# Four layers on one core: the order of the last products of each pair, postponed convolutions and turnings, and a residual on GpSimd

## The edit

At the last step of the last pair of each layer, the products go in the order P1, P6, P2, P5, P3, P7, P4 (elsewhere P1, P2, P3, P7, P5, P6, P4 as before), and VectorE waits for each as it takes it. The first residual piece no longer stands between the takes but in step 1 of the next pair. In layers 2 and 3 the last two convolutions of the up product are done in steps 2 and 4 of the down product, with GpSimd's order of work fitted to it. For the last pair's first tile in layers 2 and 3, GpSimd multiplies by the gate and adds the residual. Layer 1 loads and multiplies the second 128 columns ahead of the first, so the first product done sets its tile free at once, and turns tile 5 ahead of the steps' product. Layer 2 turns tiles 2 and 3 one part earlier. The hooks that turn halves of tiles in the down product of layers 1 and 2 begin a step earlier. In layer 3 ScalarE's part of turning tile 5 moves from the end of layer 2 into the heads of the mixer.

```diff
@@ -257,7 +257,7 @@
         def down_tokens_summed(L, i):
-            return 4 * (down_slots_before(L) + i + 1)
+            return 4 * (down_slots_before(L) + (L == 3) + i + 1)
@@ -271,6 +271,17 @@
+
+        DOWN_ORDER = ["P1", "P2", "P3", "P7", "P5", "P6", "P4"]
+        DOWN_END = ["P1", "P6", "P2", "P5", "P3", "P7", "P4"]
+        def down_order(L, q):
+            return DOWN_END if q == tiles_of(L)[0] // 2 - 1 else DOWN_ORDER
+        def down_place(L, q, name):
+            return [p for p in down_order(L, q) if p not in ("P3", "P4")].index(name) + 1
@@ -378,7 +389,7 @@
                         b0 = 2 * SSM_DI + g * SSM_N
-                        for c0, n in ((b0, 128), (b0 + 512, 128), (SSM_DI + g * 512, 512), (g * 512, 512)):
+                        for c0, n in ((b0 + 512 * (g == 0), 128), (b0 + 512 * (g > 0), 128), (SSM_DI + g * 512, 512), (g * 512, 512)):
@@ -1226,7 +1237,7 @@
                         hooks.update({(1, 1 + 2 * i + h): partial(turn_half, N, 4 + i, h) for i in range(2) for h in range(2)})
-                    at = {0: 8, 1: 11, 2: 7}[L]
+                    at = {0: 8, 1: 10, 2: 6}[L]
@@ -1253,20 +1264,21 @@
                             return mm(bank(banks[name]), a, b, start=s == 0, stop=last)
-                        def done(m):
-                            if last:
-                                m.then_inc(S("down_products_done"), 1)
...
-                        done(product("P1", a11, b11))
-                        done(product("P2", a12, b21))
-                        used(product("P3", s4, b22))
-                        pe.wait_ge(S("down_weights_summed"), down_weights_summed(L, i))
-                        done(product("P7", s3, t3))
-                        done(product("P5", s1, t1))
-                        done(product("P6", s2, t2))
-                        product("P4", a22, t4).then_inc(S("down_slots_done"), 1)
+                        operands = {"P1": (a11, b11), "P2": (a12, b21), "P3": (s4, b22), "P7": (s3, t3), "P5": (s1, t1), "P6": (s2, t2), "P4": (a22, t4)}
+                        summed = False
+                        for name in down_order(L, q) if last else DOWN_ORDER:
+                            if name in ("P7", "P5", "P6", "P4") and not summed:
+                                pe.wait_ge(S("down_weights_summed"), down_weights_summed(L, i))
+                                summed = True
+                            m = product(name, *operands[name])
+                            if name == "P3":
+                                used(m)
+                            elif name == "P4":
+                                m.then_inc(S("down_slots_done"), 1)
+                            elif last:
+                                m.then_inc(S("down_products_done"), 1)
@@ -1439,7 +1451,7 @@
                 early_tile(2, "m", t0, f, {0: lambda: outputs_begun(1), 1: lambda: outputs_taken(1)}, 3, *CTX_FIRST,
-                           {(0, 0): lambda: outputs_taken(1), (2, 0): lambda: turn_tokens(2, "m", 2), (2, 1): lambda: turn_tokens(2, "m", 3)})
+                           {(0, 0): lambda: outputs_taken(1), (1, 1): lambda: turn_tokens(2, "m", 2), (2, 0): lambda: turn_tokens(2, "m", 3)})
@@ -1706,26 +1718,27 @@
                     else:
-                        wb = ring(weights(t0), 8, 128)
+                        xb, xc = place(cv) * 1024, place(cv) * 1024
+                        wc = ring(weights(t0), 8, 128)
+                        pe.wait_ge(S("down_products_taken"), 7 * (tiles_of(0)[0] // 2 - 1) + 1)
+                        seen(1, "m", 3)
+                        for k in range(KD):
+                            m = mm(PS[:, xc:xc + LAT], wc[:, k, :], UT[:, k, 0:LAT], start=k == 0, stop=k == KD - 1)
+                        used(m)
+                        wb = ring(weights(t0 + 1), 8, 128)
                         outputs_begun(0)
-                        xb = place(cv) * 1024
-                        seen(1, "m", 3)
...
-                        wc = ring(weights(t0 + 1), 8, 128)
-                        x = place(cv) * 1024
-                        for k in range(KD):
-                            mm(PS[:, x:x + LAT], wc[:, k, :], UT[:, k, 0:LAT], start=k == 0, stop=k == KD - 1)
                         turn_tokens(1, "m", 4, b=4)
+                        turn_tokens(1, "m", 5, b=4)
...
-                        turn_tokens(1, "m", 5, b=4)
...
-                        mb.then_inc(wused, 2)
+                        used(mb)
@@ -2477,7 +2490,7 @@
                     for n in range(6):
-                        ready(cv, t0 + n if n < 2 else t0 + 2 if n == 5 else None)
+                        ready(cv, t0 + (n if g else 1) if n < 2 else t0 + 2 if n == 5 else None)
@@ -2634,7 +2647,7 @@
                 dve.wait_ge(S("down_weights_summed"), down_weights_summed(L, i))
-            def paired_down(L):
+            def paired_down(L, last_channels):
@@ -2647,20 +2660,21 @@
                     dve.wait_ge(S("down_products_taken"), taken["n"])
-                def combined(q, early):
+                def combined(q):
...
-                    dve.wait_ge(S("down_products_done"), 5 * g + 2)
+                    dve.wait_ge(S("down_products_done"), 5 * g + down_place(L, q, "P2"))
                     take(V.tensor_tensor(y1, y2, b("P2"), ALU.add))
-                    early()
-                    dve.wait_ge(S("down_products_done"), 5 * g + 5)
+                    dve.wait_ge(S("down_products_done"), 5 * g + down_place(L, q, "P6"))
                     take(V.tensor_tensor(y2, y2, b("P6"), ALU.add))
+                    dve.wait_ge(S("down_products_done"), 5 * g + down_place(L, q, "P5"))
...
+                    dve.wait_ge(S("down_products_done"), 5 * g + down_place(L, q, "P7"))
@@ -2676,7 +2690,7 @@
                         if h:
-                            post("f_residual_ready")
+                            post("f_residual_ready", 2 if q == pairs_ - 1 else 1)
@@ -2689,17 +2703,25 @@
                     if L == 0:
-                        return {2: [partial(added, q, 0, 1)], 3: [partial(added, q, 1, 0)], 4: [partial(added, q, 1, 1)],
+                        return {1: [partial(added, q, 0, 0)], 2: [partial(added, q, 0, 1)], 3: [partial(added, q, 1, 0)], 4: [partial(added, q, 1, 1)],
...
-                        return {2: [partial(added, q, 0, 1)], 3: [partial(added, q, 1, 0)], 4: [partial(norm, L, "f", a)],
+                        return {1: [partial(added, q, 0, 0)], 2: [partial(added, q, 0, 1)], 3: [partial(added, q, 1, 0)], 4: [partial(norm, L, "f", a)],
...
-                    return {2: [partial(added, q, 0, 1), partial(added, q, 1, 0)], 3: [partial(added, q, 1, 1)],
+                    return {1: [partial(added, q, 0, 0), partial(added, q, 0, 1)], 2: [partial(added, q, 1, 0)], 3: [partial(added, q, 1, 1)],
                             5: [partial(last, a)], 6: [partial(last, b)]}
+                def all_channels():
+                    last_channels(1)
+                    post("hidden_ready")
+                    post("conv_vectors_used")
                 work = {}
+                if L >= 2:
+                    work[0, 2], work[0, 4] = [partial(last_channels, 0)], [all_channels]
@@ -2713,10 +2735,11 @@
                     if s == steps - 1:
-                        combined(q, partial(added, q, 0, 0))
+                        combined(q)
...
-                        part()
+                        if L < 2 or s > 1:
+                            part()
@@ -2786,13 +2809,9 @@
                     take(V.tensor_tensor(q21, q21, bank(bb, n), ALU.add))
-                    if L >= 2:
+                    if L >= 2 and p + 1 < PAIRS[L]:
                         convolved(p, 0)
-                if L < 2:
-                    return
-                convolved(PAIRS[L] - 1, 1)
-                post("hidden_ready")
-                post("conv_vectors_used")
+                return partial(convolved, PAIRS[L] - 1)
@@ -2813,10 +2832,10 @@
                 residual(L, flow(L, "mixed", ntok), T0[L, "out"], n)
-                paired_up(L)
+                last_channels = paired_up(L)
...
-                paired_down(L)
+                paired_down(L, last_channels)
@@ -2972,10 +2991,12 @@
                         for t in (a, b):
+                            if a == tiles_of(L)[0] - 2 and t == a:
+                                act.wait_ge(S("down_tokens_summed"), down_tokens_summed(L, down_slots(L) - 1) + 4)
                             if N is None:
-                                rms(3, "final", t, "f_residual_ready", border_tiles + tiles_before(3, "f"))
+                                rms(3, "final", t, "f_residual_ready", border_tiles + tiles_before(3, "f") - (t == TL - 2))
                             else:
-                                rms(N, "m", t, "f_residual_ready", border_tiles)
+                                rms(N, "m", t, "f_residual_ready", border_tiles - (t == NT - 2))
@@ -2998,7 +3019,7 @@
```

(27 more changed lines are left out.)

## The computation

```python
def second_block(x, ctx, ...):                      # layers 2 and 3
    for i in range(DEPTH):
        a_lat = rms_norm(h_lat, g_norm_mix[i]) * (1 + sc1) + sh1
        ...                                         # the mixer gives o_lat, o_ctx
        h_lat = h_lat + ga1 * o_lat
        f_lat = rms_norm(h_lat, g_norm_ffn[i]) * (1 + sc2) + sh2
        h_lat = h_lat + ga2 * conv_ffn(f_lat, w_ffn_up[i], w_ffn_conv[i], b_ffn_conv[i], w_ffn_down[i])
        ...                                         # the same for ctx, but in the last layer
    return rms_norm(h_lat, g_norm_final)

def conv_ffn(h, w_up, w_conv, b_conv, w_down):
    u = dwconv_centred(h @ w_up, w_conv, b_conv)
    g, v = jnp.split(u, 2, axis=-1)
    return (jax.nn.silu(g) * v) @ w_down
```

## The kernel as it stood

| what | value |
| --- | --- |
| time, 3 runs | 4105.22 us (4103.78 to 4110.1) |
| profiled execution | 4101.45 us, its span 4099.5 us, granted clock 0.986 |
| TensorE busy | 3906.3 us (95%) |
| VectorE, ScalarE, GpSimd busy | 2190.2, 838.8, 575.1 us |
| one step of the down product | 14 matmuls of 128x512, 6.01 us |
| TensorE waits, layer 2's first tile, for a turned tile | 3.0 us |
| TensorE waits, layer 3's first tile, for ScalarE's copy of P1 (L2961) | 2.5 us |
| last convolution of layer 2, of layer 3 (VectorE, per half) | 4.3 us, 2.8 us |

### Profiler output for the unedited kernel

How to read it: one execution, slowest core, us unless ns; L and a number is a source line. 1 busy time by engine, 2 the same in 40 slices (tenths; PEclk the granted TensorE clock), 3 DMA queues, 4 the chain that set the end, 5 groups by cost and what they waited for, 6 DMA issues and landing times.

```text
span 4099.5 us, 47553 instructions
## 1 busy us (share of the span) xinstructions
PE 3906.3 (95%) x18322; PEld 2437.5 (59%) x18322; DVE 2190.2 (53%) x3633; ACT 838.8 (20%) x1655; POOL 575.1 (14%) x936
## 2 busy tenths in 40 slices
PE   7999999999999999999999998899999999999998
PEld 6677588844455555558744646645555444758863
DVE  0254532356667566444556016737788555538876
ACT  1166111100112312212101113521100012531000
POOL 1000000033313422400132002200001320000012
PEclk9999999999999999999999998999999999999999
DMA  5256011245412222312344212501112541002234
GB/s 186 92 187 207 21 52 62 83 165 173 137 63 93 79 84 85 106 59 93 124 165 144 72 41 84 182 25 62 52 62 72 173 166 55 22 22 83 92 124 158
DMA packets 209773, 410.69 MB, mean 100 GB/s; under 512 B 5922, under 2 KB 92280, under 8 KB 209424
## 3 DMA queue, kind: packets, MB, share of 16 engines
q1 hardware_dynamic: 203696, 386.94, 27.8%
q0 software_dynamic: 5856, 20.73, 1.6%
HBM read 405.49 MB, written 2.16 MB: 99 GB/s over the span
## 4 chain that ended last, share of the span: by engine, by line
PE 86%; DVE 7%; ACT 3%; DMA 2%; issue 1%; POOL 0%; DVEq 0%; ACTq 0%; SPq 0%
PE PS L1136 25%; PE PS L1254 18%; PE PS L1096 5%; PE PS L1069 3%; PE PS L1744 3%; PE PS L1047 3%; PE PS L1190 3%; PE PS L1758 3%; PE PS L1006 2%; PE PS L898 2%; PE PS L1745 1%; PE PS L1905 1%; PE PS L1915 1%; PE PS L1380 1%; PE PS L1349 1%
## 5 line engine op out<-in xcount | busy, mean ns | idle before, releaser
L1136 PE MATMUL PS<-UT,RING 128*128 128x256 f32 (+1 forms) x2432 | 640.0, 411 | 10.2 <-ACT BIG L2925 9.1
L1136 PEld LDWEIGHTS PS<-UT,RING 128*128 128x128 f32 x2432 | 461.5, 190 | 151.0 <-issue 14.2
L1136 PE MATMUL PS<-BIG,RING 128*128 128x256 f32 (+1 forms) x1824 | 487.7, 410 | 0.8 <-DVE BIG L2770 0.5
L1136 PEld LDWEIGHTS PS<-BIG,RING 128*128 128x128 f32 x1824 | 345.9, 190 | 106.5 <-DVEq L1981 1.5
L1254 PE MATMUL PS<-RING,BIG 128*128 128x512 f32 x810 | 376.7, 594 | 4.3 <-ACT GATE L2961 2.4
L3540 POOL TENSOR_TENSOR GATE<-BIG 128x128 f32<-128x128 f32 x68 | 33.8, 497 | 1707.5 <-DVE BIG L2776 583.3
L2631 DVE TENSOR_TENSOR RING<-RING 128x512 f32<-128x512 f32 x135 | 108.7, 805 | 297.9 <-DMA RING<-ff_w_dram 176.0
L1254 PEld LDWEIGHTS PS<-RING,BIG 128*128 128x128 f32 x810 | 152.0, 191 | 186.1 <-issue 181.6
L1254 PE MATMUL PS<-RING,RES_TMP 128*128 128x512 f32 x536 | 247.2, 604 | 16.1 <-DVE RING L2634 12.8
L1254 PE MATMUL PS<-RING,GATE 128*128 128x512 f32 x544 | 248.6, 600 | 9.6 <-DVE UT L2663 4.4
L1254 PEld LDWEIGHTS PS<-RING,RES_TMP 128*128 128x128 f32 x536 | 103.0, 193 | 148.3 <-issue 126.0
(11 more groups left out here) (457 smaller groups left out, 5986.1 us busy)
## 6 DMA issues: line engine op xcount, KB each, us to landing
RING<-ff_w_dram SPq DMA_DIRECT2D x112, 1024.0 KB, 5.0
RING<-w_mod_dram SPq DMA_DIRECT2D x48, 2048.0 KB, 8.1
RING<-w_ffn_down_dram SPq DMA_DIRECT2D x55, 1024.0 KB, 4.9
RING<-w_ffn_up_dram SPq DMA_DIRECT2D x44, 1024.0 KB, 5.1
RING<-ssm_w_in_dram SPq DMA_DIRECT2D x8, 2048.0 KB, 8.0
RING<-ssm_w_out_dram SPq DMA_DIRECT2D x4, 2048.0 KB, 7.8
RING<-w_even_in_dram SPq DMA_DIRECT2D x4, 2048.0 KB, 8.0
RING<-att_w_in_dram SPq DMA_DIRECT2D x3, 2048.0 KB, 11.7
```

What stands on the lines that cost most here:

```text
L1136: m = mm(bank(bank_, n), a[:, k, :], b[:, k, :], start=k == 0, stop=k == 3)
```

## On the chip

The edit saved 1.2% of the run time.

The changed kernel takes 4056.09 us, the kernel before in the same comparison 4106.18: a ratio of 0.9876, 95% interval 0.9859 to 0.9893, so some 50 us (44 to 58) less. In a later comparison it was 4053.16 against 4098.22, a ratio of 0.9893 (0.9876 to 0.9909). The profiled execution took 4056.83 us, its span is 4055.0 us, 44.5 less than the span before.

What follows compares the result with a forecast made beforehand. TensorE was taken to set the time (3906.3 of 4099.5 us busy), so only its idle time and the tail could be won. Terms of 33.5 us, less 3 for returning waits, gave 4074 us, 4064 to 4087 in 8 of 10 cases.

Steps and rivals of the forecast that it cites:

- the first one: Whole kernel: TensorE sets the time, so only its idle time in the touched stages and the tail can be won.
- waits that would return: Whole kernel: some of the gain returns as waits on transfers or on engines sharing the stage; 3 us taken off.
- Changes of pair in the down product: TensorE's waits for VectorE's fourth take, six places: moving the residual piece out frees 1.5 to 2.4 us each, about 11 us.
- From up to down: Start of the down products, layers 2 and 3: postponing the last convolutions cuts waits of 5.2 and 2.4 us, about 5 us.
- the fear that the transfer of weights would bring part of them back: Down products of layers 2 and 3: the weights' transfer then ends the waits, leaving a gain of about 5 us.
- Start of layer 1: Layer 1's start: the third load goes out about 20 us earlier, so its 5.7 us wait goes; 5.5 in the sum.
- Start of layer 2: Layer 2: turning a tile one part earlier takes away most of a 3.0 us wait; 2.5 in the sum.
- Layer 3: Layer 3: waits of 2.5 us for the copy of P1 and 4.6 us behind ScalarE's heads go, about 6.5 us.
- The tail: Behind TensorE's last product: one take left behind P4, GpSimd doing four operations beside VectorE's four; about 3 us earlier.
- The way to end slower: Postponed convolutions, 14.2 us of VectorE, paid in full by TensorE, last residual lengthened, gains absorbed by mixers: about 4115 us; slower 0.02.

## Afterwards

### Why the prediction was wrong: waits were priced at their idle time

The prediction was 4074 us, with 4064 to 4087 as the range; measured were 4056.09. The direction was right, the size too small by 18 us. The step that failed is the first one: that only TensorE's idle time, and the tail behind its last product, can be won. The sum was of idle time alone, and the matmuls stretched behind each wait stood in it at nothing.

**The main cause of the gain.** Most of TensorE's waits at the changes of pair, layer and product are gone, and the matmuls that ran at half clock behind some of them run at full clock again. The span fell by 44.5 us: 33.3 of idle time (span less TensorE's busy time, 193.2 to 159.9) and 11.2 of busy time, with the same number of matmuls. Of the busy time 9.4 us stood behind four waits that are gone, three in the down products and one at layer 3's first weighted product (1.8, 3.2, 1.8 and 2.6 us). The rest is the balance of differences that go both ways, some of them from execution to execution alone, such as 6.1 us more in layer 1's scan and 2.9 less in layer 2 ahead of its down product. In a second execution of the changed kernel the busy time was 16.3 us less than before.

The prediction's terms came to 33.5 us, close to the idle part, and then 3 were taken off for waits that would return. The 11.2 us of busy time and these 3 explain some 14 of the 18 us. The other 4 no trace here shows: the prediction counted from a median of 4105.22 us, and the profiled execution of the kernel before took 4101.45.

That the sum met the idle part is partly luck. The four down products lost 22.4 us of idle time where the terms gave 18.5. The starts of layers 1 to 3 and the tail lost 9.1 where they gave 15, since waits came back there: 2.19 us at layer 2's second turning and 1.5 us for a transfer at layer 3's first tile.

In the kernel before, timeline and clock at the start of layer 2's down product:

```profile
3160.73 1.02 PE L1254 MATMUL PS<-RING,RES_TMP 128*128 128x512 f32 x2
3166.91 5.49 PE L1254 MATMUL PS<-RING,RES_TMP 128*128 128x512 f32 x6 [5.15 <-DVE RING L2634]
```

```profile
3166.90:3172.90 6.00, 5.99 (x7) 2.52 (x8) 3.06 (x4) 0.00 (x0) 1.05 (x2) 0.50 0.53 175
```

Six matmuls took 5.49 us where six take 2.74, at a granted clock of 0.50, the lower of the two levels (1.2 of 2.4 GHz): the wait cost 5.15 us and 3.2 more, counting the rows behind. Four waits made on purpose in the changed kernel, by having VectorE repeat a sum, of 2.76 to 8.90 us, cost 22.1 us of idle time and 9.6 us of stretched matmuls. The Trainium skill, page "TensorE: Matmul & The Clock Gate", section "What's actually happening", has the engine drop to half rate after idle time and return only with activity; the rows agree, 0.50 behind 5.15 us of waiting, though not behind every wait (2.41 us at the start of layer 3's down product were followed by a clock of 1.00).

**Changes of pair in the down product: predicted 11 us.** VectorE's fourth take, for which TensorE waits, stood behind a residual piece. The six waits for it, 12.0 us, are all gone, so the mechanism and the idle term were right. Missing were 1.8 us of stretch behind each of two of them, and a wait of 2.40 us for ScalarE's copy of P1 at layer 2's second change, which had been left out of the sum:

```profile
3301.25 1.95 PE L1254 MATMUL PS<-RING,BIG 128*128 128x512 f32 x4 [2.40 <-ACT GATE L2961]
```

ScalarE was held by turning half a tile, which ended 0.1 us before the copy began. The wait stood at 2.40 us in both kernels with a single part of the change and is gone with the whole; that the hooks beginning a step earlier took it away is likely, but no run has them alone. With only the residual piece moved the kernel was 11.0 us faster, the down product of layer 0 6.3 us shorter (299.8 to 293.5), but the start of layer 1 5.1 us longer (81.1 to 86.2): a wait for VectorE there grew from 0.4 to 2.6 us. With the new order of the last products added (the changed kernel with layer 1's old start) that wait was 0.7 us, so the new order is what keeps the moved piece from being paid there.

**From up to down: predicted 5 us.** TensorE waited for sums of the weights that VectorE formed behind the last convolutions. The waits of 5.15 and 2.41 us went whole; the fear that the transfer of weights would bring part of them back was wrong. With the convolutions alone postponed, the two down products got 10.2 and 3.0 us shorter and the kernel 14.4 us faster. Together with the changes of pair and the hooks, layer 2's down product fell from 223.2 to 204.9 us, 18.3 us, where the terms of the prediction gave some 9 to 10, an estimate from its shares for this stretch (3.4, 3.7 and the 2.5 for layer 3's first tile).

**Start of layer 1: predicted 5.5 us.** The wait of 5.7 us for the third load went, and the stage fell from 81.1 to 76.9 us. But the scan behind it took 653.8 us instead of 649.4, with 6.1 us more of TensorE's busy time, and nothing was left: start and scan are 730.5 us before and 730.7 after. With the old start put back they are 731.4 us, in a second execution of the changed kernel 728.0. From layer 0's last product to layer 1's up product the four executions with the new start took 717.6, 717.7, 720.8 and 721.8 us, three with the old one 720.5, 721.4 and 721.9 (a fourth, with the residual piece moved alone, is left out as its longer start is another matter): some 2 us less in the mean, inside the spread. Why is only partly settled. The scan alone took 640.1 to 645.1 us in the four executions with the new start and 637.8 to 639.6 in the four with the old one, and it also differs between executions of one kernel (644.0 and 640.1). Behind one wait of 1.72 us in it TensorE ran some 10 us at a clock of 0.51 to 0.53 in three of the four with the new start and at 1.00 in all with the old one. Whether the new start itself brings this about is open.

**Start of layer 2: predicted 2.5 us.** This term was too large. The 3.0 us wait was replaced by one of 2.19 ahead of the second turning, and the wait for the first weights grew from 2.1 to 2.6. The layer up to its down product got 1.5 us shorter, with 1.4 us more idle time and 2.9 less busy time.

**Layer 3: predicted 6.5 us.** The larger of its two terms, 4.6 us, was the wait behind ScalarE's heads. It went because ScalarE no longer turns the last tile ahead of them. With that turning put back the kernel was 6.0 us slower, since the wait of 4.96 us (0.89 without) was followed by 64 matmuls in 30.55 us instead of 27.73. Up to the end of attention the layer gave 6.2 us (47.8 + 190.1 against 44.1 + 187.6). The smaller term, 2.5 us for the copy of P1 at the layer's first tile, gave 1.0 of idle time: TensorE now waits 1.5 us there for the transfer of the weights.

**The tail: predicted 3 us.** It went from 14.6 to 11.9 us, so the size was right. The reading that one take is left behind the last product was not: one take needs it, but two began behind it (four before). GpSimd's operations of 1.27 us run beside VectorE's, but not free of each other: one multiplication of VectorE took 1.54 instead of 0.69 us.

**The way to end slower**, that 14.2 us of VectorE's postponed convolutions would be paid in full by TensorE, did not happen: VectorE's free time of some 3 us per step of 6 took them in without a wait.

### What to carry to other kernels

Price a wait of TensorE by what stands behind it too: compare the rows behind it with their usual length and read the granted clock there, before summing idle time. When work is moved out of a chain that TensorE waits for, look where it lands at the last repetition: the moved residual piece alone lengthened the next stage by 5.1 us here, and it took the new order of products to keep it out. A gain at the start of a stage of short matmuls has to be read at the stage's end, and in more than one execution.

### What was not expected of the hardware

The stretch behind a wait hardly depends on how long the wait was. In the down products there was none behind waits of 1.31 to 1.66 us. Behind 1.96 to 2.41 us there was none or 1.6 to 1.9 us, and the same wait differed between executions (2.41 us without and 2.40 with 1.8 us, at the same place in layer 3). Behind 2.76 to 8.90 us, there and at the first weighted product of layer 3, it was 1.5 to 3.2.

Elsewhere in the kernel shorter waits were followed by it too, though not each time. Behind one of 1.45 us in layer 0 the granted clock was 0.79 over 8 us in the kernel before and 1.00 in the changed one:

```profile
401.00:409.00 8.00, 5.89 (x60) 4.90 (x56) 1.62 (x5) 4.08 (x13) 0.00 (x0) 0.79 0.05 16
```

```profile
402.00:410.00 8.00, 5.64 (x66) 4.25 (x62) 1.61 (x5) 5.52 (x15) 0.00 (x0) 1.00 0.07 25
```

One wait of 5.25 us in layer 1 that no kernel here changes was followed by 2.9, 2.3, 1.5, 3.1, 2.5, 1.5, 1.6 and 2.1 us of stretch in eight executions, the last two of the same kernel. Such differences are a part of what makes a kernel's time vary by a few us between executions, which is the size of the smaller parts of this change.
